# Hybrid attention, stick-breaking heads: running products less one meet differences of neighbouring value rows, in place of their differences meeting the rows

## The chip, the cores and the metric

The kernel runs as one program on one core of a Trainium2 chip. The metric is the device time of that core in microseconds (us), from one launch of the whole program. The engines are TensorE (PE, with its weight loads shown as PEld), VectorE (DVE), ScalarE (ACT), GpSimd (POOL) and SyncE (SP); each has its own instruction queue and they meet through semaphores. All times are of fp32 work unless a row says bf16.

## What is computed

The program runs two blocks one after the other. The first has two hybrid attention layers on 512 tokens of width 1024; the second (Hyena and windowed attention mixers, each with a mixture of experts) isn't touched. In a hybrid layer three kinds of heads share one input projection: four differential heads, eight stick-breaking heads and eight forgetting heads. The change is in the second kind:

```python
def stick_breaking_attention(q, k, v):
    scale = q.shape[-1] ** -0.5
    for i in range(seq // Q_BLOCK):              # four blocks of 128 queries
        z = jnp.einsum('bhqd,bhkd->bhqk', q[:, :, q0:q1], k[:, :, :q1]) * scale
        strict = pos[:q1][None, :] < pos[q0:q1][:, None]
        log_keep = jnp.where(strict, jax.nn.log_sigmoid(-z), 0.0)
        log_rest = lax.cumsum(log_keep, axis=3, reverse=True) - log_keep
        a = jnp.where(strict, jnp.exp(jax.nn.log_sigmoid(z) + log_rest), 0.0)
        outs.append(jnp.einsum('bhqk,bhkd->bhqd', a, v[:, :, :q1]))
```

With R[k] the product of sigmoid(-z) over all keys from k to the last of the block row (1 past the end, and masked keys count 1), the weight is a[k] = R[k+1] - R[k]. So the output, the sum of a[k] v[k], is also the sum of (R[k] - 1) (v[k-1] - v[k]), with zero for the row ahead of the first.

## The kernel before

The program is a chain of phases; at the end of each, PE, ACT and DVE meet (`end_phase`), and POOL clears that phase's semaphores. A hybrid layer has three: projection, attention, output. The attention phase is written out by hand, not scheduled: each engine has its own loop over 48 units, a unit being (kind, pair, i) with two heads in a pair (one differential head with its two maps) and i a block of 128 queries that meets (i + 1) x 128 keys. Kinds run 0, 1, 2 (differential, stick-breaking, forgetting), four pairs each, four blocks each. Unit u is worked in steps that run LAG = 3 units apart:

- **PE** (`pe_attn`), step s: the scores of unit s (L948, the masks by a bf16 matmul in L953, for kind 2 the forget bias in L951), then the transposes of the weights of unit s - 3 (L966), and at i = 0 the product with the value rows of the pair before (`pe_pv`, L983). Scores of s wait for the probabilities of s - 2, since there are two pairs of score banks. For kinds 1 and 2 the transposes of both heads use banks 4 and 5, so those of unit u wait until ACT has copied those of u - 1.
- **ACT** (`act_attn`), step s: the copy of the transposed weights of unit s - 3 out of PSUM (L1000), then for unit s the exponentials (L1016, kinds 0 and 2) or the sigmoid of the negated scores (L1010, kind 1).
- **DVE** (`dve_attn`), step s: the maxima of unit s (L1040, not for kind 1), then the weights of unit s - 1. For kind 1 these are two running products from the right, one per head (L1053), and one subtraction of neighbouring columns for both heads (L1056); for the other kinds they are small operations and scalings (L1060 to L1070). Once a pair, it reads the finished output of a pair out of PSUM (L1025, L1028).

POOL does nothing in the attention phase; in the projection phases it folds weights and inputs (L556). The weights of unit u lie in `P_SETS[u % 4]`, 516 columns wide, with column 512 set to 1.0 ahead of the loop (L1031), since the subtraction reads one column past the end. The value rows lie in `VN`, keys on the partitions, `VN[:, 4:8, :]` for kind 1.

Of the kernel before, what the change touches and what calls it, by code (L numbers as in the profile page):

```python
# [186 lines left out]
def build(nc, a, out):  # L187

    with ExitStack() as ctx:
# [177 lines left out]
        def dve_setup(A):  # L367
            nc.vector.memset(ONES, 1.0).then_inc(A.mark("a_ready"), 1)
            nc.vector.memset(MISC[:, 0:1], EPS).then_inc(A.mark(), 1)
            nc.vector.memset(MISC[:, 1:2], 1.0).then_inc(A.mark("b_ready"), 1)  # L370
            nc.vector.memset(MISC[:, 2:3], 0.0).then_inc(A.mark(), 1)
            for i, sem in enumerate(X_IN):
                A.e.wait_ge(S[sem], 16)
                x = XT[:, 2 * i + 1, :]
                tt(SQ[:, 2 * i + 1, :], x, x, ALU.mult).then_inc(A.mark("squares_v"), 1)
            A.e.wait_ge(S["const_in"], 48)
            nc.vector.tensor_copy(IDB, IDENT).then_inc(A.mark(), 1)
            end_phase(A)
# [594 lines left out]
        def pe_pv(A, hh):  # L973
            kind, pair = HEADS[hh]
            A.e.wait_ge(S["turned_out"], NQ * (hh + 1))
            if hh >= 2:
                A.e.wait_ge(S["o_out"], hh - 1)
            wt = weights_t(hh)
            wide = P if kind == 0 else 64
            for j in range(NQ):  # L980
                for c in range(P // wide):
                    col = pair * P + c * wide
                    m = mm(ps[c * wide:(c + 1) * wide, 6 + hh % 2, j * P:T], VN[:, kind * 4 + j, col:col + wide],  # L983
                           wt[:, c, j * 512 + j * P:(j + 1) * 512], start=(j == 0), stop=(j == NQ - 1))
            m.then_inc(A.mark("o_full"), 1)

        def act_attn(A):
            mxn = 0
            for s in range(len(UN) + LAG):
                if s >= LAG:  # L990
                    u = s - LAG
# [5 lines left out]
                    n, b = (1, 4 + u % 2) if kind == 0 else (2, 4)  # L997
                    dst = weights_t(hh).rearrange("p c (j q) -> p c j q", q=512)[:, :, 0:i + 1, i * P:(i + 1) * P]
                    src = ps[:, b:b + n, 0:(i + 1) * P].rearrange("p c (j q) -> p c j q", q=P)
                    act(dst, src, ACT.Copy).then_inc(A.mark("turned_out"), 1)  # L1000
                if s < len(UN):
                    kind, pair, i = UN[s]
                    kw = (i + 1) * P
# [16 lines left out]
        def dve_attn(A):  # L1020
# [6 lines left out]
                    g = GT[:, 4 * kind + pair, :]  # L1027
                    tt(g, ps[:, 6 + hh % 2, :], g, ALU.mult).then_inc(A.mark("o_out"), 1)  # L1028

            for pset in P_SETS:  # L1030
                nc.vector.memset(pset[:, :, 512:513], 1.0).then_inc(A.mark(), 1)  # L1031
            A.e.wait_ge(*A.last)
            for s in range(len(UN) + LAG + 1):
                if s < len(UN):
                    kind, pair, i = UN[s]
# [6 lines left out]
                if 1 <= s <= len(UN):  # L1042
# [7 lines left out]
                    if kind == 1:  # L1050
                        for c in range(2):
                            keep = pset[:, c, 512 - kw:512][:, ::-1]
                            nc.vector.tensor_tensor_scan(keep, keep, one_col.to_broadcast([P, kw]), 1.0, ALU.mult, ALU.mult)\  # L1053
                                .then_inc(A.mark(), 1)
                        A.e.wait_ge(*A.last)
                        tt(pset[:, :, 512 - kw:512], pset[:, :, 513 - kw:513], pset[:, :, 512 - kw:512], ALU.subtract)\  # L1056
                            .then_inc(A.mark("weights"), 1)
                    else:
                        p0, p1 = pset[:, 0, 0:kw], pset[:, 1, 0:kw]
                        nc.vector.reciprocal(inv, sums).then_inc(A.mark(), 1)  # L1060
# [2385 lines left out]
        def _(e):  # L3446
# [3 lines left out]
            for p in range(PHASES_TO_SWA + 3):  # L3450
                if p in (1, 1 + H_PHASES):
                    pool_hyb_proj(A, p // H_PHASES)
                if p == PHASES_TO_SWA - 3:
                    pool_ctx_b(A)
                if p == PHASES_TO_SWA - 2:
                    pool_first_gate(A)
                if p == PHASES_TO_SWA - 1:
                    pool_experts(A, MOES[0])
                clear_last_phase(A)
# [121 lines left out]
```

## Time and profile before

| | |
|---|---|
| median of 3 runs | 3177.88 us (3177.78 to 3178.67) |
| span of the profiled execution | 3177.3 us, 0.6 us below the median |
| PE, DVE, ACT, POOL busy, of the span | 95%, 47%, 23%, 11% |
| attention phase of the first layer | from 318.86 us |
| attention phase of the second layer | from 855.33 us |
| kind 1 in them, first scan to last subtraction | 358.66 to 398.78 us, 893.24 to 933.36 us |

The run's own time of the profiled execution isn't recorded beside its span, so the span is set against the median of the other runs. The shares are averages over phases of different limits: PE is busy 95% of the whole span, and yet in the attention phases it waits for other engines. What a change in attention is worth is read from the waits there, so the rows below are cut from those two phases, and from the projection phase where POOL and DVE work side by side. The busy time of a matmul group ends at a modelled point; where a gap of some tenths matters, start times are the better guide.

### The profile page before, as it was taken

How to read it: one execution, taken by the hardware profiler on the slowest of the kernel's cores; microseconds unless marked ns; L12 is line 12 of the kernel's file. 1: busy time of each engine (PE TensorE's matmuls, PEld its weight loads, DVE VectorE, ACT ScalarE, POOL GpSimd, SP SyncE). 2: the span in 40 equal slices, each digit the busy share in tenths (PEclk: the TensorE clock that was granted, in tenths of full speed). 3: DMA queues.
4: the chain of work that ended last, by engine and by line, in shares of the span. 5: the costliest groups of instructions: out<-in, count | busy, mean ns of one | idle time of the engine just before them, and what ended most of it. 6: DMA issues, size and time to landing. Idle time of an engine off the chain costs nothing.

```text
span 3177.3 us, 36092 instructions
## 1 busy us (share of the span) xinstructions
PE 3005.1 (95%) x14479; PEld 1659.0 (52%) x14479; DVE 1491.1 (47%) x2829; ACT 724.1 (23%) x1521; POOL 355.3 (11%) x218
## 2 busy tenths in 40 slices
PE   8999899998989899999999999999989887999998
PEld 5888443787744344446856533333345543444443
DVE  5994842998392434675575311211144753011112
ACT  1210542121262201111124201100015642111111
POOL 4553000655200000000001100000000000000000
PEclk9999999999999899999999899999999998999999
DMA  5452003456201222110412799999931003999997
GB/s 225 164 194 80 27 1 129 155 184 244 80 1 40 108 83 106 36 53 8 169 67 88 314 389 399 376 389 377 396 122 56 24 3 148 412 421 421 421 421 295
DMA packets 89896, 606.07 MB, mean 191 GB/s; under 512 B 10809, under 2 KB 11612, under 8 KB 19205
## 3 DMA queue, kind: packets, MB, share of 16 engines
q1 hardware_dynamic: 79776, 575.70, 45.4%
q0 software_dynamic: 4432, 15.73, 1.6%
q10 hardware_dynamic: 5524, 12.35, 1.2%
q8 instruction: 116, 1.90, 0.2%
q14 instruction: 48, 0.39, 0.0%
HBM read 592.73 MB, written 11.01 MB: 190 GB/s over the span
## 4 chain that ended last, share of the span: by engine, by line
PE 63%; DVE 7%; ACT 2%; issue 1%; another core or an unknown queue 0%; DVEq 0%; ACTq 0%; PEldq 0%
PE ps L1359 8%; PE ps L2763 7%; PE ps L2725 7%; PE ps L2776 4%; PE ps L2742 4%; PE ps L2806 4%; PE ps L1092 3%; PE ps L3056 2%; PE ps L2613 2%; PE ps L1457 2%; PE ps L2815 2%; PE ps L2529 2%; PE ps L2630 2%; PE ps L1697 2%; PE ps L3217 1%; PE ps L1509 1%
## 5 line engine op out<-in xcount | busy, mean ns | idle before, releaser
L611 PE MATMUL ps<-mem 128*128 128x256 f32 x1792 | 393.3, 381 | 13.2 <-DVE mem L641 10.8
L611 PEld LDWEIGHTS ps<-mem 128*128 128x128 f32 x1792 | 340.3, 191 | 65.5 <-DVE mem L641 14.4
L556 POOL TENSOR_TENSOR mem<-mem 128x512 f32<-128x512 f32 (+1 forms) x160 | 301.7, 1885 | 535.2 <-DVE mem L852 276.5
L754 DVE SCALAR_TENSOR_TENSOR mem<-mem 128x1024 f32<-128x1024 f32 x160 | 254.7, 1632 | 13.8 <-DMA mem<-in_ada_w 12.9
L1359 PE MATMUL ps<-mem 128*128 128x512 f32 (+1 forms) x768 | 254.7, 494 | 2.9 <-ACT mem L1200 2.9
L2763 PE MATMUL ps<-mem 128*64 128x512 f32 x1024 | 223.3, 594 | 0.0
L2725 PE MATMUL ps<-mem 128*64 128x512 f32 x1024 | 222.5, 592 | 0.7 <-ACT mem L2659 0.7
L1359 PEld LDWEIGHTS ps<-mem 128*128 128x128 f32 x768 | 147.5, 193 | 109.5 <-issue 98.3
L641 DVE TENSOR_TENSOR mem<-ps,mem 128x256 f32<-128x256 f32 x308 | 121.3, 418 | 111.9 <-PE ps L611 68.4
L1092 PE MATMUL ps<-mem 128*128 128x512 f32 x384 | 169.6, 597 | 1.8 <-DVEq L156 1.8
L2915 DVE TENSOR_TENSOR mem<-ps,mem 128x512 f32<-128x512 f32 x16 | 11.1, 691 | 314.1 <-PE ps L2725 314.1
L2763 PEld LDWEIGHTS ps<-mem 128*64 128x64 f32 x1024 | 72.2, 137 | 150.4 <-issue 150.4
L2725 PEld LDWEIGHTS ps<-mem 128*64 128x64 f32 x1024 | 74.2, 137 | 145.7 <-issue 144.8
L609 PE MATMUL ps<-mem 128*128 128x256 f32 x672 | 146.3, 379 | 1.0 <-POOL mem L556 1.0
L609 PEld LDWEIGHTS ps<-mem 128*128 128x128 f32 x672 | 127.6, 190 | 18.7 <-issue 1.4
L2913 DVE SCALAR_TENSOR_TENSOR mem<-ps,mem 128x512 f32<-128x512 f32 x16 | 12.0, 750 | 233.8 <-PE ps L2763 233.8
L2776 PE MATMUL ps<-mem 128*32 128x512 f32 x1024 | 118.0, 602 | 0.0
L1092 PEld LDWEIGHTS ps<-mem 128*128 128x128 f32 x384 | 71.5, 190 | 88.3 <-issue 85.6
L2742 PE MATMUL ps<-mem 128*64 128x512 f32 x512 | 113.4, 595 | 1.1 <-ACT mem L2865 1.1
L2806 PE MATMUL ps<-mem 128*64 128x512 f32 x512 | 113.4, 595 | 0.0
L1873 POOL TENSOR_TENSOR mem<-mem 128x512 f32<-128x512 f32 x8 | 10.1, 1265 | 849.5 <-ACT mem L1746 849.5
L948 PE MATMUL ps<-mem 64*128 64x128 f32 (+3 forms) x384 | 83.5, 514 | 21.4 <-ACT mem L1016 15.7
(420 smaller groups left out, 4156.9 us busy)
## 6 DMA issues: line engine op xcount, KB each, us to landing
mem<-in_moe_w SPq DMA_DIRECT2D x384, 1024.0 KB, 13.9
mem<-in_w_in SPq DMA_DIRECT2D x48, 1024.0 KB, 8.1
mem<-in_ada_w SPq DMA_DIRECT2D x48, 1024.0 KB, 5.0
mem<-in_hy_w_in SPq DMA_DIRECT2D x24, 1024.0 KB, 6.9
mem<-in_w_out SPq DMA_DIRECT2D x12, 1024.0 KB, 6.0
mem<-in_k_win_l SPq DMA_DIRECT2D x8, 1024.0 KB, 6.9
mem<-in_hy_w_out SPq DMA_DIRECT2D x8, 1024.0 KB, 5.0
mem<-in_sw_w_in SPq DMA_DIRECT2D x6, 1024.0 KB, 7.1
```

What stands on the lines that cost most here:

```text
L556: gp(out, x, y, op).then_inc(A.mark(sem), 1)
L609: m = mm(seven(l, unit), y[:, k, u * P:(u + 1) * P], x[:, k, :], start=(k == 0), stop=(k == 3))
L611: m = mm(seven(l, unit), x[:, k, :], y[:, k, :], start=(k == 0), stop=(k == 3))
L641: tt(out, seven(l, unit), x, ALU.add).then_inc(A.mark(sem), 1)
L754: stt(PRODUCT if again else w, w, 1.0, C_ROWS[:, z, :], ALU.mult, ALU.mult, accum_out=mod(layer, b // KD, b % KD, z))\
L1092: m = mm(ps[:, b, :], Wr[slot[n]][:, k, b * P:(b + 1) * P], GT[:, 4 * c + k, :], start=(n == 0 and k == 0), stop=(n == 2 and k == 3))
L1359: m = mm(ps[:, j % 4, 0:L], Wc[s][:, k, (j % 4) * P:(j % 4 + 1) * P], H[:, k, :], start=(k == 0), stop=(k == KD - 1))
L2725: m = mm(ps[64 * x:64 * x + 64, part, :], lat(k), w[x][:, k % 4, :], start=(k == 0), stop=(k == KD - 1))
L2742: m = mm(ps[64 * x:64 * x + 64, 7, :], m_.AT[:, k, :], w[x][:, k % 4, :], start=(k == 0), stop=(k == KD - 1))
L2763: m = mm(ps[64 * x:64 * x + 64, part, :], m_.XS[e // GROUP % 2][:, k, e % GROUP, 0:CAP_L], w[x][:, k % 4, :], start=(k == 0), stop=(k == K ...
L2776: m = mm(ps[32 * i:32 * i + CAP_C, 4, :], m_.XS[e // GROUP % 2][:, k, e % GROUP, CAP_L:], w[i][:, k % 4, :], start=(k == 0), stop=(k == KD ...
L2806: m = mm(ps[64 * x:64 * x + 64, 7, :], m_.AT[:, k, :], w[k // 4 * 2 + x][:, k % 4, :], start=(k == 0), stop=(k == KD - 1))
```

## The change

For kind 1 the weights that DVE leaves are now the running products themselves; the subtraction L1056 is gone, and with it the columns of ones. ACT, which copies the transposed weights out of PSUM anyway, takes one off each by a bias column of -1 (in place of `Copy`, `Identity` with that column; kinds 0 and 2 keep `Copy`). The value rows of kind 1 are turned in place into differences, previous row less this one, once a layer: ACT's queue sends two copies within SBUF, shifted by one row, into a free buffer (127 partitions of 8 KB, and the three rows that cross a block's edge), POOL clears the one row that has no predecessor, waits for both copies and makes four subtractions of 128x512. PE's first product of kind 1 waits for these four.

```diff
+            nc.vector.memset(MISC[:, 3:4], -1.0).then_inc(A.mark(), 1)
...
+            if (kind, pair) == (1, 0):
+                A.e.wait_ge(S["m_ready"], NQ)
...
+        STICK_V, V_BEFORE = VN[:, 4:8, :], v(RIGHT_ + 1024, 4, 512)
+        def pool_attn(A):
+            A.last, A.counts = None, {}
+            nc.gpsimd.memset(V_BEFORE[0:1, 0, :], 0.0).then_inc(A.mark(), 1)
+            A.e.wait_ge(*A.last)
+            A.e.wait_ge(S["const_in"], 32)
+            for t in range(NQ):
+                nc.gpsimd.tensor_tensor(STICK_V[:, t, :], V_BEFORE[:, t, :], STICK_V[:, t, :], ALU.subtract).then_inc(A.mark("m_ready"), 1)
+            A.last, A.counts = None, {}
...
         def act_attn(A):
+            A.e.dma_start(V_BEFORE[1:P], STICK_V[0:P - 1]).then_inc(S["const_in"], 16)
+            A.e.dma_start(V_BEFORE[0:1, 1:NQ, :], STICK_V[P - 1:P, 0:NQ - 1, :]).then_inc(S["const_in"], 16)
...
-                    act(dst, src, ACT.Copy).then_inc(A.mark("turned_out"), 1)
+                    if kind == 1:
+                        act(dst, src, ACT.Identity, bias=MISC[:, 3:4]).then_inc(A.mark("turned_out"), 1)
+                    else:
+                        act(dst, src, ACT.Copy).then_inc(A.mark("turned_out"), 1)
...
-            for pset in P_SETS:
-                nc.vector.memset(pset[:, :, 512:513], 1.0).then_inc(A.mark(), 1)
-            A.e.wait_ge(*A.last)
...
-                                .then_inc(A.mark(), 1)
-                        A.e.wait_ge(*A.last)
-                        tt(pset[:, :, 512 - kw:512], pset[:, :, 513 - kw:513], pset[:, :, 512 - kw:512], ALU.subtract)\
-                            .then_inc(A.mark("weights"), 1)
+                                .then_inc(A.mark("weights" if c else None), 1)
...
+                if p in (2, 2 + H_PHASES):
+                    pool_attn(A)
```

On DVE, at the first pair of kind 1 in the first layer, the order of instructions before is this (a scan stands in these listings as SCALAR_TENSOR_TENSOR; L1053 is the scans, L1056 the subtraction, L1025 the reading of a finished output):

```order
L1053 SCALAR_TENSOR_TENSOR mem<-mem 128x128 x2
L1056 TENSOR_TENSOR mem<-mem 128x2x128
L1025 COPY mem<-ps 128x512
L1053 SCALAR_TENSOR_TENSOR mem<-mem 128x256 x2
L1056 TENSOR_TENSOR mem<-mem 128x2x256
L1053 SCALAR_TENSOR_TENSOR mem<-mem 128x384 x2
L1056 TENSOR_TENSOR mem<-mem 128x2x384
```

and now, at the same place (L1070 is the scans, L1045 the reading):

```order
L1070 SCALAR_TENSOR_TENSOR mem<-mem 128x128 x2
L1045 COPY mem<-ps 128x512
L1070 SCALAR_TENSOR_TENSOR mem<-mem 128x256 x2
L1070 SCALAR_TENSOR_TENSOR mem<-mem 128x384 x2
L1070 SCALAR_TENSOR_TENSOR mem<-mem 128x512 x2
```

The scans follow each other directly; no other DVE instruction has moved. On POOL, between the projection and the attention phase of the first layer, stood before (L556 is the folding, ISA the clearing of semaphores at a phase's end):

```order
L556 TENSOR_TENSOR mem<-mem 128x1024 x4
L556 TENSOR_TENSOR mem<-mem 128x512 x8
L167 ISA x3
L556 TENSOR_TENSOR mem<-mem 128x1024 x4
L556 TENSOR_TENSOR mem<-mem 128x512 x8
```

and now:

```order
L557 TENSOR_TENSOR mem<-mem 128x1024 x4
L557 TENSOR_TENSOR mem<-mem 128x512 x8
L167 ISA
L995 MEMSET mem 1x512
L999 TENSOR_TENSOR mem<-mem 128x512 x4
L167 ISA x2
```

The new POOL work stands at the head of the attention phase, after the projection's semaphores are cleared, so its four subtractions run while DVE and PE are in kind 0. ACT has its two copies at the same place, ahead of its first exponential, and the number of activation table loads is the same in both programs (35).

## Rows read from the trace of the kernel before

**Rows 1.** The core: span in us and mean granted TensorE clock.
```profile
core 0: 3177.3 us, clock 0.978
```
**Rows 2.** Stretches, a head pair of kind 1 each: length, busy per engine, PEclk, DMA share.
```profile
core 0: us, PE busy (x) PEld busy (x) DVE busy (x) ACT busy (x) POOL busy (x), PEclk, DMA share, GB/s
369.10:378.93 9.83, 8.63 (x60) 4.80 (x61) 9.69 (x14) 5.09 (x8) 0.00 (x0) 1.00 0.00 0
...
903.68:913.51 9.83, 8.63 (x60) 4.79 (x61) 9.69 (x14) 5.09 (x8) 0.00 (x0) 1.00 0.00 0
```
**Rows 3.** The same stretch, instructions of L1056 alone: length, DVE busy.
```profile
369.10:378.93 9.83, 3.30 (x4) 1.00 0.00 0
```
**Rows 4.** PE in order of time: start, us, line, tiles [idle before and its releaser].
```profile
369.10 1.06 PE L966 MATMUL ps<-mem 128*128 128x128 f32 x8 [1.08 <-DVE mem L1056]
...
377.44 0.29 PE L953 MATMUL ps<-mem 128*128 128x128 bf16 x2
378.93 1.07 PE L966 MATMUL ps<-mem 128*128 128x128 f32 x8 [1.20 <-DVE mem L1056]
...
380.99 0.29 PE L953 MATMUL ps<-mem 128*128 128x128 bf16 x2
381.11 0.44 PE L966 MATMUL ps<-mem 128*128 128x128 f32 x2
```
**Rows 5.** ACT in order of time, the copy that Rows 4's last transposes follow.
```profile
380.03 1.02 ACT L1000 ACTIVATE mem<-ps 128x1024 f32<-128x1024 f32 x1 [2.03 <-PE ps L966]
```
**Rows 6.** All engines in order of time, where kind 2 begins.
```profile
397.55 1.23 DVE L1056 TENSOR_TENSOR mem<-mem 128x1024 f32<-128x1024 f32 x1
...
399.47 0.48 ACT L1016 ACTIVATE mem<-ps,mem 128x256 f32<-128x256 f32 x1 [1.13 <-DVE mem L1040]
...
400.54 0.70 PE L948 MATMUL ps<-mem 64*128 64x512 f32 x2 [0.52 <-ACT mem L1016]
```
**Rows 7.** ACT groups: line, shapes, count | busy us, mean ns | idle before.
```profile
L1333 ACT ACTIVATE mem<-ps,mem 128x512 f32<-128x512 f32 x24 | 16.4, 687 | 135.4 <-PE ps L1359 133.0 <-DVE mem L1432 1.7 <-DVE mem L1424 0.8
...
L1000 ACT ACTIVATE mem<-ps 128x512 f32<-128x512 f32 x24 | 14.3, 597 | 21.8 <-PE ps L966 21.8
```
**Rows 8.** ACT before its first exponential, and issue of one DMA from ACT's queue.
```profile
856.65 1.28 ACT L1016 ACT_TABLE_LOAD   x1 [1.41 <-DVE mem L1040]
...
11.93 0.46 ACTq L777 DMA_DIRECT2D mem<-in_k_rope  x1
```
**Rows 9.** DMA issues from 316 to 330 us: count, KB each, us to landing.
```profile
mem<-in_w_out SPq DMA_DIRECT2D x2, 1024.0 KB, 5.9
```
**Rows 10.** POOL groups over the whole span: the mean of one.
```profile
L1873 POOL TENSOR_TENSOR mem<-mem 128x512 f32<-128x512 f32 x8 | 10.1, 1265 | 849.5 <-ACT mem L1746 849.5
```
**Rows 11.** PE in order of time, the first product with value rows of kind 1.
```profile
371.64 2.38 PE L983 MATMUL ps<-mem 128*64 128x512 f32 x16
```
**Rows 12.** DVE, then POOL, in order of time in the first projection phase.
```profile
109.14 1.22 DVE L754 SCALAR_TENSOR_TENSOR mem<-mem 128x1024 f32<-128x1024 f32 x1
...
110.29 2.28 DVE L754 SCALAR_TENSOR_TENSOR mem<-mem 128x1024 f32<-128x1024 f32 x1
...
110.14 7.18 POOL L556 TENSOR_TENSOR mem<-mem 128x512 f32<-128x512 f32 x4 [6.72 <-PE ps L611]
```
**Rows 13.** DVE groups in one head of kind 0, 872.33 to 880.95 us.
```profile
L1067 DVE SCALAR_TENSOR_TENSOR mem<-mem 128x384 f32<-128x384 f32 (+3 forms) x4 | 2.2, 551 | 0.1
L1065 DVE TENSOR_SCALAR mem<-mem 128x384 f32<-128x384 f32 (+3 forms) x4 | 1.5, 386 | 0.1
...
L1063 DVE TENSOR_TENSOR mem<-mem 128x1 f32<-128x1 f32 x4 | 0.6, 158 | 0.1
```
**Rows 14.** DVE's waits in kind 0: 326 to 337 us, then 863 to 870 us.
```profile
L1040 DVE TENSOR_REDUCE mem<-ps 128x2 f32<-128x1024 f32 (+3 forms) x5 | 4.5, 901 | 1.5 <-PE ps L953 1.5
...
L1040 DVE TENSOR_REDUCE mem<-ps 128x2 f32<-128x1024 f32 (+3 forms) x4 | 3.3, 819 | 0.2 <-PE ps L953 0.2
```
**Rows 15.** Stretches, phase start to a matmul of the first kind-1 pair, each layer.
```profile
318.86:358.68 39.82, 33.22 (x168) 16.93 (x168) 32.56 (x87) 25.73 (x82) 0.00 (x0) 0.83 0.12 50
855.33:893.26 37.93, 30.47 (x168) 15.71 (x168) 32.31 (x87) 25.73 (x82) 0.00 (x0) 0.91 0.13 53
```

## The prediction

> **What bounds the kernel now.** I read the span first [rows 1], then the stretches inside the attention phases, then PE's waits there, and last what stands beside them on DVE and ACT. The span is 3177.3 us and the median 3177.88, so 0.6 us lies around the profiled span; I take that 0.6 as unchanged, and subtract gains from the median.
>
> In kind 1 a pair takes 9.83 us in either layer, and DVE is busy 9.69 of them, PE 8.63, ACT 5.09 [rows 2]. The reader should see that DVE has no room and PE has. PE's wait is always at one place, the eight transposes of the longest block: 1.08 us in the first pair, 1.20 in the second, with L1056 named as the releaser [rows 4]; the third pair repeats the second, and the second layer repeats the first. These idle times run from a modelled end. By starts, the mask matmul L953 hands on 0.12 us after it began (380.99 to 381.11), so the transposes at 378.93 could have begun at 377.56: the real wait is 1.37 us, and 0.17 more than shown also in the first pair, 1.25 [rows 4]. The fourth pair doesn't wait there. Its delay shows when kind 2 begins: the maxima on DVE stand behind the last subtraction (397.55, 1.23 us), ACT waits 1.13 us for them, and PE 0.52 us for ACT [rows 6].
>
> **The change part by part.** *The subtraction goes.* Per pair four instructions, 3.30 us of DVE [rows 3], so DVE would need about 6.5 of 9.83 us, and PE's 9.83 - 1.37 = 8.46 us sets the pair. DVE then has nearly 2 us of room and can't be late again at these transposes. Gain per layer: 1.25 + 1.37 + 1.37 at the transposes and 0.52 at the entry into kind 2, 4.51 us. What comes after, kind 2 and the output phase, waits for PE or starts from it and moves up as a whole. The ones in column 512 (four tiny memsets) ran while DVE waited for the first scores: nothing. The one new memset at the program's start runs while the input is on its way: nothing.
>
> *ACT's copy takes a bias column.* 128x512 out of PSUM is 597 ns in L1000 and 687 ns in L1333, an Identity with a bias column: 0.09 us a copy [rows 7]. ACT has room, but PE waits for single copies: one begins at 380.03 and lasts 1.02, so ends at 381.05, and the next transposes start at 381.11, just when PE was ready anyway [rows 4, 5]. That cover is exactly used up. Copies and scores both grow with the block, so the other long blocks are as tight. I count nine transposes in a layer that follow a copy so closely, and a tenth copy that stands ahead of the table load at the entry into kind 2: 10 x 0.09 = 0.9 us. Bounds: none of the 16 on the path (0) and all (1.4). Table loads: 35 before and after, nothing.
>
> So one layer gains 4.51 - 0.9 = 3.6, both 7.2 us, if the new work at the head of the phase costs nothing.
>
> *Two copies within SBUF.* ACT issues them where it idles 1.41 us ahead of its first exponential, at 0.46 us each [rows 8]: 0.92, hidden. They are queued behind the two 1 MB loads that SP sent just before, which took 5.9 us [rows 9]; another 1 MB at that pace lands 6 to 9 us into the phase. POOL's four subtractions, 1.27 us each when undisturbed [rows 10], then take 5 us or more and end some 15 us into the phase. PE needs them at 371.64, 52.8 us into it [rows 11]. Its new wait is free with over 35 us to spare; only the products and all later transposes are queued behind it.
>
> *POOL beside DVE.* This is the term I weigh most. In the projection phase DVE's L754 takes 1.22 us alone and 2.28 us while POOL subtracts; the four POOL instructions beside it take 7.18 in place of about 5 [rows 10, 12]. So one POOL instruction can hold up one DVE instruction by up to 1.06 us, four by 4.2 us a layer. Below nothing isn't possible: no DVE work goes. DVE is held only when it wants to start an instruction of that sort. In a kind-0 head of 8.62 us the scalings and the small product of SBUF operands are 2.2 + 1.5 + 0.6 = 4.3 us, half [rows 13]; the maxima read PSUM. Half of 4.2 is 2.1 us of delay in each layer. In the first layer this falls where DVE waits 1.5 us for a slow PE anyway, in the second where it waits 0.2 us [rows 14]: 0.6 and 1.9 reach the end, 2.5 together. Ends: 0, and 2 x 4.2 - 1.7 = 6.7 us. Whether L1065, a scaling with one SBUF operand, is held at all no row shows; without it 2.8 of 8.62 us are exposed, 1.4 of delay, all hidden in the first layer, 1.2 in the second. I keep it in, since it is nearest to L754 (fp32, SBUF to SBUF).
>
> The Trainium skill, "SBUF — State Buffer", section "Who interferes with whom", says that an instruction with two SBUF inputs, and a tensor_scalar in its two-port mode, fight with GpSimd for one pair of ports, that the second to come stops until the first has ended, and that a reduction never does. The wait of 1.06 us above is such a stop by its numbers; for the tensor_scalar no run here shows it. By that rule 2.5 us are lost, and 1.2 if the tensor_scalar were free of it.
>
> Sum: 7.2 - 2.5 = 4.7 us, 3177.9 - 4.7 = **3173.2 us**.
>
> **The rivals.** *POOL disturbs little.* If the copies land so that POOL falls into DVE's waits, or only L1067 is held, 0 to 1.2 us are lost: 3170.7 to 3171.9. For it: DVE's waits in the first layer [rows 14]. Against it: in the second layer DVE has none. If in addition ACT's bias lay off the path, the gain would be 9.0: 3168.9.
>
> *POOL disturbs fully.* Each of the four holds DVE for 1.06 us in both layers: 6.7 lost, gain 0.5, 3177.4. For it: with POOL running back to back, DVE's long L754 was held each time [rows 12]. Against it: half of DVE's kind-0 time isn't of that sort.
>
> *The change doesn't take the wait away.* The transposes would then wait for ACT's slower copies, not DVE, for all of the 1.37 us. That needs a copy 1.3 us longer; a bias column is 0.09 [rows 7]. The time would be 3177.9 or a little more. Very unlikely.
>
> *Slower: half clock.* Both attention phases open after an idle PE, and part of kind 0 runs at the lower of TensorE's two clocks, 1.2 GHz. The same 168 matmuls took 39.82 us at a mean clock of 0.83 in the first layer and 37.93 at 0.91 in the second [rows 15]. The shares put 13.5 and 6.8 us at half clock, so 6.7 us more of it cost 1.89 us, 0.28 us each. If POOL's hold on DVE starves PE and the clock stays low, the gain of 4.7 is eaten at 17 us more of half clock over both layers, and the loss passes 0.2% at 40 us more. Kind 0 to its end in both layers would be 57 us more, 16 us: 3189. Against it: in both layers the clock came back within kind 0, since it is 1.00 in kind 1 [rows 2].
>
> **How the numbers follow.** Chances: the forecast with losses of 1.3 to 5 us, 0.62; little disturbed, 0.22; fully disturbed or no wait gone, 0.12; half clock to 3184 and above, 0.04. The range leaves out the half clock and the outer parts of both neighbours: 3169.9 (between a gain of 7.2 and 9.0) to 3177.0 (close to full disturbance). 0.2% is 6.4 us, about what a measurement of this kernel can tell from no change; that puts the border at 3171.5, which only the little disturbed case reaches. Faster 0.23, within 0.2% 0.72, slower 0.05.
>
> **What would show it.** In the profile after: pairs of kind 1 at 8.7 us, PE's wait at the eight transposes gone from DVE and some hundredths after each ACT copy; copies in kind 1 at 0.69 us for 128x512; no 1.13 us wait on ACT at the entry into kind 2. POOL at 6 to 9 us into each attention phase, four subtractions of 1.3 to 2 us, and next to them DVE's L1067 or L1065 up to 1.06 us longer than before; kind 0 about 0.6 us longer in the first layer and 1.9 in the second. The prediction is wrong if kind 0 is unchanged (then about 3170.7), if pairs of kind 1 stay above 9 us, or if the low clock lasts longer in either phase.

## The result, and the profile after

The changed kernel takes 3228.29 us (median of 4 runs, 3227.81 to 3228.89) beside 3178.28 us for the kernel before: ratio 1.0155, 95% interval 1.0143 to 1.0166. The forecast was 3173.2, within 3169.9 to 3177.0. So the change costs 50 us where I expected a gain of 4.7.

The span [rows 1] is now

```profile
core 0: 3226.6 us, clock 0.971
```

49.3 us more. Look first where the phase opens [rows 8]. ACT in order of time, with ACTq its instruction queue, first layer, then second:

```profile
319.65 1.24 ACTq L1004 DMA_DIRECT2D mem<-mem  x1
320.91 19.74 ACTq L1005 DMA_DIRECT2D mem<-mem  x1
340.69 1.28 ACT L1036 ACT_TABLE_LOAD   x1 [21.14 <-issue]
```
```profile
883.12 0.69 ACTq L1004 DMA_DIRECT2D mem<-mem  x1
883.84 20.81 ACTq L1005 DMA_DIRECT2D mem<-mem  x1
904.68 1.28 ACT L1036 ACT_TABLE_LOAD   x1 [21.66 <-issue]
```

L1004 is the copy of 127 rows, L1005 the one of the three edge rows, 6 KB. ACT's queue sits in the issue of the small copy for 19.74 and 20.81 us; before, ACT idled 1.41 us here in either layer. Everything that follows the exponentials waits with it. PE and DVE, first layer:

```profile
342.84 1.65 PE L949 MATMUL ps<-mem 64*128 64x384 f32 x4 [21.65 <-ACT mem L1036]
```
```profile
342.82 0.17 DVE L1074 RECIPROCAL mem<-mem 128x2 f32<-128x2 f32 x1 [20.90 <-ACT mem L1036]
```

Why the issue takes so long shows in the stretches after it (length, busy per engine, PEclk, DMA share, GB/s):

```profile
320.00:324.00 4.00, 1.19 (x12) 0.53 (x8) 1.12 (x2) 0.00 (x0) 0.52 (x1) 0.91 1.02 422
328.00:332.00 4.00, 0.00 (x0) 0.00 (x0) 0.00 (x0) 0.00 (x0) 0.00 (x0) 0.50 0.06 27
```

While the two loads of `w_out` come in, all 16 DMA engines are busy and move 422 GB/s. Then the share is 0.06, one engine of sixteen, and 27 GB/s: the 127 rows go over a single DMA engine. At that pace 1 MB takes 38 us, by my estimate. PE meanwhile is idle and its granted clock is 0.50 (1.2 GHz). POOL's wait shows when the copy has landed, 46 us into the phase where I had written 6 to 9 [rows 9]; beside it stands DVE:

```profile
365.97 5.38 POOL L999 TENSOR_TENSOR mem<-mem 128x512 f32<-128x512 f32 x4 [45.38 <-DMA mem<-mem]
```
```profile
366.15 1.31 DVE L1079 TENSOR_SCALAR mem<-mem 128x384 f32<-128x384 f32 x1
367.50 1.50 DVE L1081 SCALAR_TENSOR_TENSOR mem<-mem 128x384 f32<-128x384 f32 x1
369.44 0.70 DVE L1077 TENSOR_TENSOR mem<-mem 128x1 f32<-128x1 f32 x1
370.18 1.45 DVE L1079 TENSOR_SCALAR mem<-mem 128x512 f32<-128x512 f32 x1
378.06 0.42 DVE L1079 TENSOR_SCALAR mem<-mem 128x384 f32<-128x384 f32 x1
378.52 0.62 DVE L1081 SCALAR_TENSOR_TENSOR mem<-mem 128x384 f32<-128x384 f32 x1
379.54 0.16 DVE L1077 TENSOR_TENSOR mem<-mem 128x1 f32<-128x1 f32 x1
379.73 0.49 DVE L1079 TENSOR_SCALAR mem<-mem 128x512 f32<-128x512 f32 x1
```

The last four rows are the same operations undisturbed. Four instructions beside POOL are longer by 0.89, 0.88, 0.54 and 0.96, together 3.3 us. PE starves, and its granted clock goes down once more, to 0.81 in the second of these stretches:

```profile
368.00:372.00 4.00, 2.01 (x13) 0.84 (x11) 3.90 (x6) 1.19 (x5) 3.35 (x3) 1.00 0.00 0
372.00:376.00 4.00, 2.44 (x9) 0.79 (x10) 3.82 (x11) 1.96 (x6) 0.00 (x0) 0.81 0.02 4
```

What the change was made for does happen. The pairs of kind 1 [rows 2] take 8.77 us in both layers, where they took 9.83:

```profile
400.60:409.37 8.77, 8.77 (x63) 4.81 (x61) 6.63 (x9) 5.44 (x9) 0.00 (x0) 1.00 0.01 2
964.18:972.95 8.77, 8.77 (x62) 4.80 (x61) 6.63 (x9) 5.45 (x9) 0.00 (x0) 1.00 0.00 0
```

PE shows no idle time in them any more, and the eight transposes [rows 4] start 0.22 us after the mask matmul, where 0.12 was the least before:

```profile
400.38 0.28 PE L954 MATMUL ps<-mem 128*128 128x128 bf16 x2
400.60 1.10 PE L967 MATMUL ps<-mem 128*128 128x128 f32 x8
```

ACT's copies carry the bias at the price of [rows 7]:

```profile
L1018 ACT ACTIVATE mem<-ps,mem 128x512 f32<-128x512 f32 x4 | 2.7, 687 | 5.9 <-PE ps L967 5.9
```

At the entry into kind 2 [rows 6] ACT no longer waits for the maxima, and PE's matmul has no wait ahead of it:

```profile
419.13 0.48 ACT L1036 ACTIVATE mem<-ps,mem 128x256 f32<-128x256 f32 x1
...
420.77 0.70 PE L949 MATMUL ps<-mem 64*128 64x512 f32 x2
```

To see where the 49.3 us come from I cut the span at starts of PE instructions. "Head" runs from the phase's first score matmul to the first head's product with its value rows, "middle" from there to the product of the last pair of kind 1, all in us:

| | before | after | difference |
|---|---|---|---|
| start to first attention phase | 318.86 | 319.63 | +0.8 |
| first layer, head | 17.29 | 35.87 | +18.6 |
| first layer, middle | 66.33 | 67.21 | +0.9 |
| first layer, kind 2 to the output phase | 39.22 | 39.22 | 0 |
| output phase and second projection | 413.63 | 421.18 | +7.5 |
| second layer, head | 15.40 | 36.15 | +20.8 |
| second layer, middle | 66.34 | 66.99 | +0.6 |
| second layer, kind 2 to the output phase | 39.22 | 39.22 | 0 |
| the rest | 2201.01 | 2201.13 | +0.1 |

The two heads are 39.3 of the 49.3. The middle hides two terms, the gain in kind 1 and POOL beside DVE. And 7.5 us are lost in a stretch where nothing was changed. The experiments take these apart. In the tables of the experiments "head" and "middle" are measured in the same way, and in both layers. They come from one profiled execution of each kernel.

### The profile page after: what moved, and what is told of

The parts are those of the page before. It is cut to its first block, busy times and chain, and to the rows that moved or that the text cites. A ratio compares the mean times of both kernels' runs of the same rounds, so it can differ in the third digit from the quotient of the medians.

```text
span 3226.6 us, 36067 instructions
## 1 busy us (share of the span) xinstructions
PE 3013.6 (93%) x14479; PEld 1664.3 (52%) x14479; DVE 1480.8 (46%) x2790; ACT 727.1 (23%) x1521; POOL 364.0 (11%) x228
## 4 chain that ended last, share of the span: by engine, by line
PE 63%; DVE 6%; ACT 2%; issue 1%; ACTq 1%; another core or an unknown queue 0%; DVEq 0%; PEldq 0%
PE ps L1373 8%; PE ps L2777 7%; PE ps L2739 7%; PE ps L2790 4%; PE ps L2756 3%; PE ps L2820 3%; PE ps L1106 3%; PE ps L3070 2%; PE ps L2627 2%; PE ps L2829 2%; PE ps L2543 2%; PE ps L1471 2%; PE ps L2644 2%; PE ps L1711 2%; PE ps L3231 1%; PE ps L1523 1%
## 5 line engine op out<-in xcount | busy, mean ns | idle before, releaser
L612 PEld LDWEIGHTS ps<-mem 128*128 128x128 f32 x1792 | 341.4, 191 | 70.0 <-DVE mem L642 19.8
L755 DVE SCALAR_TENSOR_TENSOR mem<-mem 128x1024 f32<-128x1024 f32 x160 | 261.0, 1671 | 13.7 <-DMA mem<-in_ada_w 13.4
```

Source lines behind the costliest of these rows:

```text
L612: m = mm(seven(l, unit), x[:, k, :], y[:, k, :], start=(k == 0), stop=(k == 3))
L755: stt(PRODUCT if again else w, w, 1.0, C_ROWS[:, z, :], ALU.mult, ALU.mult, accum_out=mod(layer, b // KD, b % KD, z))\
```

## The experiments

The theory that the trace suggests: the 127-row copy lies on one DMA engine, ACT is held in whatever it issues next behind it, and that is the loss; POOL and the bias are terms beside it. The rivals: copies within SBUF are slow as such, the one-partition copy is the slow one, or the loss comes from POOL and the low clock. All copies on ACT's or POOL's queue move the same rows. Where "before" is given without a ratio it is the run beside on the same chip; on the chips of these runs the kernel before took 3175.2 to 3184.4 us, so differences under 3 us are read from the traces.

**Another cut of the rows.**

```diff
-            A.e.dma_start(V_BEFORE[1:P], STICK_V[0:P - 1]).then_inc(S["const_in"], 16)
+            A.e.dma_start(V_BEFORE[1:113], STICK_V[0:112]).then_inc(S["const_in"], 16)
+            A.e.dma_start(V_BEFORE[113:P], STICK_V[112:P - 1]).then_inc(S["const_in"], 16)
```

> The 127-row copy is cut into 112 rows and 15 rows; the third copy (three rows' edge) and everything else stay. Theory (one DMA engine of 16 carries all 127 rows, since 127 has no divisor up to 16, and ACT is held in its next issue behind it): 112 rows go over 16 engines and 15 rows over 15, the copies land within 10 us of the phase's start in place of 46, ACT's three issues take some 0.5 to 1.3 us each in place of 1.2 and 19.7 to 20.8, the first exponential comes at most 2 us later than before, and the time falls from 3228 to between 3170 and 3182 (3178.3 before, minus 7.2 for the removed subtractions, plus 2.5 for POOL beside DVE, plus up to 2 for a third issue in both layers, and up to 7 either way in the second projection phase, where DVE and POOL meet otherwise). Rival (copies within SBUF are slow as such, whatever their shape): ACT is still held some 20 us and the time stays within 3215 to 3230.

Measured: 3187.56 us, ratio to before 1.0025 (1.0016 to 1.0035). ACT's three issues, and the landings of 112 rows (896 KB) and 15 rows (120 KB), the last column in us:

```profile
319.88 0.63 ACTq L1004 DMA_DIRECT2D mem<-mem  x1
320.53 1.39 ACTq L1005 DMA_DIRECT2D mem<-mem  x1
321.95 0.56 ACTq L1006 DMA_DIRECT2D mem<-mem  x1
322.54 1.28 ACT L1037 ACT_TABLE_LOAD   x1 [2.76 <-issue]
```
```profile
mem<-mem ACTq DMA_DIRECT2D x1, 896.0 KB, 10.8
mem<-mem ACTq DMA_DIRECT2D x1, 120.0 KB, 10.7
```

The hold is gone, and with it 41 us. Copies within SBUF are not slow as such: the same bytes land in 10.8 us when the rows can be shared out. The time is still 5.6 us above the range; the trace has the stretch between the attention phases at 420.93 us, and that needs an explanation of its own ("A stretch that nobody touched", below).

**Another order, and another queue.** The same two copies, first with the edge ahead of the 127 rows, then uncut from POOL's queue:

```diff
-            A.e.dma_start(V_BEFORE[1:P], STICK_V[0:P - 1]).then_inc(S["const_in"], 16)
             A.e.dma_start(V_BEFORE[0:1, 1:NQ, :], STICK_V[P - 1:P, 0:NQ - 1, :]).then_inc(S["const_in"], 16)
+            A.e.dma_start(V_BEFORE[1:P], STICK_V[0:P - 1]).then_inc(S["const_in"], 16)
```

> The two copies of ACT change places: the one-partition edge first, the 127 rows second. Theory (an issue is held behind a long copy on one DMA engine): both issues take about 1 us each, ACT is free, PE starts within 2 us of before, the 127 rows still land about 46 us into the phase, POOL subtracts 46 to 52 us into it, just ahead of PE's need at 52.8; the time is between 3170 and 3186. Rival (the one-partition copy itself is slow to issue): ACT is held some 20 us in that copy, the time stays at 3225 to 3230.

> Both copies, uncut, are issued by POOL from its own queue in place of ACT. Theory (ACT held by the second issue): ACT and PE start as before whatever the copies take; if they land 46 us into the phase POOL is ready just in time; 3168 to 3182. Rival (the loss sits in POOL's subtractions beside DVE or in the low clock of kind 0 that they cause, not in ACT's hold): the loss stays above 20 us, 3200 or more.

Measured: 3182.63 us (ratio 1.0012, 1.0002 to 1.0021) and 3179.77 us (1.0001, 0.9991 to 1.0011). ACT and POOL with the edge first:

```profile
319.38 0.64 ACTq L1004 DMA_DIRECT2D mem<-mem  x1
320.05 1.17 ACTq L1005 DMA_DIRECT2D mem<-mem  x1
321.25 1.28 ACT L1036 ACT_TABLE_LOAD   x1 [1.97 <-issue]
```
```profile
365.22 6.56 POOL L999 TENSOR_TENSOR mem<-mem 128x512 f32<-128x512 f32 x4 [44.90 <-DMA mem<-mem]
```

One line moved takes away 46 us. The copy is as slow as ever and lands 46 us into the phase, but nothing is queued behind it. POOL is done at 371.78, 52.4 us into the phase, and that is a little too late for PE's first product of kind 1:

```profile
371.93 2.37 PE L986 MATMUL ps<-mem 128*64 128x512 f32 x16 [0.66 <-ACT mem L1018]
```

The row names ACT, but the copy of ACT that this product needs had ended at 370.38, and POOL 0.15 us before the product starts; so the 0.66 us are a wait for POOL. The second layer has the same, 0.65. So the loss is the hold: the small copy costs nothing, and the late landing 0.7 us a layer. From POOL's queue the same uncut 127 rows land in 9.7 us:

```profile
mem<-mem POOLq DMA_DIRECT2D x1, 1016.0 KB, 9.7
```

**The hold alone.** The kernel before, plus only the two copies, POOL waiting for them:

```diff
+            A.e.dma_start(V_BEFORE[1:P], STICK_V[0:P - 1]).then_inc(S["const_in"], 16)
+            A.e.dma_start(V_BEFORE[0:1, 1:NQ, :], STICK_V[P - 1:P, 0:NQ - 1, :]).then_inc(S["const_in"], 16)
```

> The kernel before, with the two copies of the change on ACT's queue and POOL waiting for them, and nothing else of the change: DVE still subtracts, nobody uses what is copied. Theory (ACT's hold is the loss): 3178 plus 2 x 20.6 us, minus up to 2 for a phase that starts in better clock, plus 0 to 7 for the second projection phase: 3217 to 3227. Rival (the loss comes from the subtractions or from the products that wait for them): 3178 to 3185.

Measured: 3224.15 us, ratio 1.0138 (1.0123 to 1.0154). Heads 35.53 and 36.10 us in place of 17.29 and 15.40, middles 66.34 and 66.36, unchanged, and the stretch between at 421.27. With the subtractions of both kinds as before, two copies that nobody reads make most of the loss, 44.8 of some 50 us.

**What the hold scales with.** Three cuts that stay, all or in part, on one DMA engine. First two copies of 127 rows with half the bytes each:

```diff
-            A.e.dma_start(V_BEFORE[1:P], STICK_V[0:P - 1]).then_inc(S["const_in"], 16)
+            A.e.dma_start(V_BEFORE[1:P, 0:2], STICK_V[0:P - 1, 0:2]).then_inc(S["const_in"], 16)
+            A.e.dma_start(V_BEFORE[1:P, 2:4], STICK_V[0:P - 1, 2:4]).then_inc(S["const_in"], 16)
```

> The 127-row copy is cut into two copies of 127 rows with half the bytes each, both on ACT's queue, then the edge. Both still lie on one DMA engine. Theory A (an issue is held only when more than about half a megabyte is outstanding on the one engine: ACT was held 19.7 us, and the engine moves 27 GB/s, so 0.53 MB had gone by then): the second issue goes at once, the third is held some 20 us, as the second was, and the time stays at 3222 to 3230. Theory B (an issue is held until the copy ahead of it has been taken up whole): the second and the third are held about 19 us each or the last one half of it, PE starts 30 to 40 us late, 3245 to 3270.

Measured: 3247.31 us in one run. Neither theory's numbers fit well: the second issue is held 11.3 us, the third 19.8, ACT starts 32.6 us after idling began.

```profile
320.32 1.24 ACTq L1004 DMA_DIRECT2D mem<-mem  x1
321.59 11.31 ACTq L1005 DMA_DIRECT2D mem<-mem  x1
332.93 19.84 ACTq L1006 DMA_DIRECT2D mem<-mem  x1
352.80 1.28 ACT L1037 ACT_TABLE_LOAD   x1 [32.58 <-issue]
```

The second layer has 12.1 and 19.8. So smaller copies on the same engine are worse, and theory A is out. Then 67 rows and 60, and 97 and 30 (67 and 97 are primes):

```diff
+            A.e.dma_start(V_BEFORE[1:68], STICK_V[0:67]).then_inc(S["const_in"], 16)
+            A.e.dma_start(V_BEFORE[68:P], STICK_V[67:P - 1]).then_inc(S["const_in"], 16)
```

> The 127 rows as 67 rows (a prime, so on one DMA engine if only a divisor of the row count can share it out) and 60 rows, both on ACT's queue, then the edge. When ACT's held issue was let go, 0.675 MB or 82 rows of 8 KB were still to land in the changed kernel, 0.37 to 0.39 MB or 90 to 95 rows of 4 KB with the copy in two halves. Rows theory (an issue is held until no more than some 80 to 95 rows of the copy ahead are outstanding): 67 rows never hold anybody, each issue takes 0.5 to 1.4 us, PE starts at most 2.5 us later than before. Bytes theory (0.55 MB ahead; an issue is held until 0.37 MB or less are outstanding): the second issue is held 7 us or more. In both the 67 rows land some 25 us into the phase, at 27 GB/s, the 60 rows sooner.

> As the run with 67 and 60 rows, with 97 rows (prime) and 30. Rows theory: 2 to 15 of the 97 rows must have gone before the second issue is let go, at 0.30 us a row from some 4 to 6 us into the phase: a hold of 4 to 10 us in the second issue, PE 3 to 9 us late, in both layers. Bytes theory: the hold is 14 us or more (0.79 MB ahead, 0.37 may stay). If the hold belongs to any copy on one engine, whatever its length, it is near 20 us.

Measured, one run each: 3193.42 us and 3214.73, beside 3183.45 for before. ACT's issues with 67 and 60, then with 97 and 30:

```profile
318.94 1.25 ACTq L1004 DMA_DIRECT2D mem<-mem  x1
320.22 0.91 ACTq L1005 DMA_DIRECT2D mem<-mem  x1
321.16 1.27 ACTq L1006 DMA_DIRECT2D mem<-mem  x1
322.46 1.28 ACT L1037 ACT_TABLE_LOAD   x1 [3.63 <-issue]
```
```profile
319.50 1.25 ACTq L1004 DMA_DIRECT2D mem<-mem  x1
320.79 12.27 ACTq L1005 DMA_DIRECT2D mem<-mem  x1
```

67 rows (0.55 MB) hold nobody (ACT idles 3.6 us for three issues), though they too lie on one engine: from 327 to 347 us the DMA share is 0.06 to 0.07 in most stretches of 2 us. 97 rows hold for 12.3 us (12.0 in the second layer), 127 for 19.7. The half copy of 127 rows, 0.52 MB and so no more bytes than the 67 rows, held for 11.3. So more than the bytes ahead counts, and the rows ahead fit. When ACT was let go, 82 rows were still to land in the changed kernel (24.9 us at 27 GB/s), 78 with 97 rows ahead (23.6 us), and 90 to 95 rows of 4 KB with the halves. In bytes these are 0.67, 0.64 and 0.37 to 0.39 MB, which no single number of bytes fits. For 97 rows the 12.3 us lie between the two theories' numbers, 4 to 10 and 14 or more; mine was too low, since the loads of `w_out` kept the engines until some 325 us, and only then does the copy go at its full pace. That an issue is let go at some 80 to 95 outstanding rows fits all four; that it is exactly a number of rows isn't shown.

**The terms of the sum.** Without copies and POOL's subtractions; then also without the bias column; then with POOL's subtractions but no copies:

```diff
-                    if kind == 1:
-                        act(dst, src, ACT.Identity, bias=MISC[:, 3:4]).then_inc(A.mark("turned_out"), 1)
-                    else:
-                        act(dst, src, ACT.Copy).then_inc(A.mark("turned_out"), 1)
+                    act(dst, src, ACT.Copy).then_inc(A.mark("turned_out"), 1)
```

> Leaves out the two copies and POOL's four subtractions in both layers (the products of kind 1 meet plain value rows); DVE is without its subtractions and ACT's copies carry the bias, as in the changed kernel. This prices the rest of the change alone. By the prediction's terms: 4.51 us a layer gained and 0.9 lost to the bias, 7.2 in both, 3171.1; with the bias wholly on the path (1.4 a layer) 3172.1, with none of it 3169.3. If the loss had nothing to do with the copies and subtractions the time would be near 3228. The second projection phase may add up to 7 us either way.

> As the run without copies and subtractions, and ACT's copies of kind 1 without the bias column as well (the differences and the minus one are left out). Prices the bias: by the prediction 0.9 us a layer, so the second attention phase takes 116.5 us in place of 117.41, and the gain over before is 4.5 us in place of 3.55. If the bias costs nothing on the path, 117.4; if all 16 copies are on it, 116.0.

> The changed kernel without its two copies: POOL's four subtractions run at the very head of the attention phase, 0 to 6 us into it, against what stands in the buffer (the copies are what is left out). This prices POOL beside DVE by itself, over the run without copies and subtractions (3172.9). By the runs with an issue order or queue changed: 2.5 to 2.7 us a layer, 3178. By the prediction's term: 0.6 and 1.9 us, 3175.4. If DVE waits for ACT and PE anyway at the head of the phase: under 1 us a layer, 3173 to 3175.

| | time, ratio | heads | middles |
|---|---|---|---|
| before | 3179.09 to 3179.84 | 17.29, 15.40 | 66.33, 66.34 |
| no copies, no subtractions | 3172.87, 0.9980 (0.9971 to 0.9990) | 15.41, 15.41 | 62.79, 62.78 |
| no bias either | 3169.84, 0.9968 (0.9956 to 0.9980) | 16.11, 15.40 | 61.87, 61.89 |
| no copies, POOL at the phase's start | 3180.84, 1.0006 (0.9997 to 1.0015) | 16.68, 17.96 | 62.77, 62.77 |

The middles say it to a tenth: DVE's subtraction was worth 4.45 us a layer (66.34 - 61.89; forecast 4.51), the bias costs 0.89 to 0.92 (forecast 0.9). Stretches of one pair each, without and with the bias:

```profile
905.14:913.64 8.50, 8.50 (x62) 4.80 (x60) 6.63 (x9) 5.09 (x9) 0.00 (x0) 1.00 0.00 0
```
```profile
907.74:916.50 8.76, 8.76 (x62) 4.80 (x60) 6.64 (x9) 5.44 (x9) 0.00 (x0) 1.00 0.00 0
```

Without the bias the first attention phase took 117.18 us and the second 119.23, where I had expected 116.5; the 2.7 us more lie in kind 2, at a lower clock (below), and not in the bias.

The heads are a poor measure, since they vary from 15.4 to 17.4 us with the clock at which the phase opens, in kernels that don't differ there: 15.40 us at a mean clock of 0.78 and 17.29 at 0.61 in the kernel before. POOL at the phase's start came to 3180.84 us, above all three times that I had expected, and most of that can't be put down to POOL: it holds two DVE instructions, for 0.94 and 0.96 us, the middles don't move, and the heads of 16.68 and 17.96 are 1.3 and 2.6 longer than without POOL, which is within their spread or little outside it.

So I read the price of POOL's four subtractions from the middles, over the 62.79 us without them. It depends on where they fall. From POOL's queue, some 11 to 17 us into the phase, it is 1.0 and 1.2 us in the two layers, with an unknown part in the heads. With the edge first, against the first pair of kind 1, it is 2.0 in both, of which 1.2 is PE's wait for scans that DVE finishes late and 0.7 the late landing. In the midst of kind 0 it is more: 4.4 and 4.2 in the changed kernel, 3.7 and 4.2 with 67 rows ahead, 4.5 and 4.4 with 97.

**A stretch that nobody touched.** From the first output phase to the second attention phase the kernel before took 413.6 us, every other kernel here 414 to 422. In the trace the two part company some 20 us after POOL begins to fold in the second projection phase. POOL there, before and after (the phase is 21.0 us later in the second):

```profile
578.04 2.62 POOL L556 TENSOR_TENSOR mem<-mem 128x512 f32<-128x512 f32 x2 [0.17 <-POOL mem L556]
581.09 4.29 POOL L556 TENSOR_TENSOR mem<-mem 128x512 f32<-128x512 f32 x2 [0.43 <-POOL mem L556]
```
```profile
599.05 6.24 POOL L557 TENSOR_TENSOR mem<-mem 128x512 f32<-128x512 f32 x4 [0.17 <-POOL mem L557]
```

Before, DVE's L754 had begun at 580.84, ahead of POOL, and took 1.21 us; after, POOL was first and DVE's L755 at 601.84 took 2.32. From there on DVE falls behind, its long instructions come to 3.36 us, and the loads that wait for it come later. So I tried to delay POOL there by itself, in the kernel before:

```diff
+            if l:
+                nc.gpsimd.memset(MISC[:, 12:13], 0.0).then_inc(S["pool_step"], 1)
+                nc.gpsimd.memset(MISC[:, 13:14], 0.0).then_inc(S["pool_step"], 1)
```

> The kernel before with nothing of the change, but with two tiny POOL memsets (128x1) ahead of POOL's folding in the second projection phase, which start it some 0.2 to 0.5 us later there. It asks whether the stretch from the first output phase to the second attention phase, 413.6 us before and 415 to 421 in every changed kernel so far, is set by which of DVE and POOL starts first by chance. Chance: the stretch becomes 415 to 421 us too, with the time up by as much, 3181 to 3187. Rival (something that the change does carries over into the second projection phase): the stretch stays within 413 to 414.5, the time within 3177 to 3181.

> The kernel before once more, unchanged, for a second profile. If the stretch between the two attention phases is chance from one execution to the next, it is no longer 413.6 us but up to 421; if it belongs to the program, 413 to 414.5. The attention phases should take 122.8 and 121.0 us again, the first one up to 2 less if its clock comes back sooner.

Measured: with the two memsets 3184.64 us, ratio 1.0012 (1.0003 to 1.0022), the stretch 418.86; POOL now goes through as after the change:

```profile
577.46 6.22 POOL L556 TENSOR_TENSOR mem<-mem 128x512 f32<-128x512 f32 x4 [0.17 <-POOL mem L556]
```

The memsets, 0.1 us each, didn't delay POOL against DVE: the second of these subtractions starts 1.46 us ahead of DVE's instruction, where it was 1.45 before and 1.44 after the change. The two come so close together that some hundredths of a us decide who is first, and with the memsets it was POOL.

The kernel before once more: 3179.60 us, ratio 0.9998 (0.9989 to 1.0008), the stretch 415.02, with DVE first as in its first profile. Its runs lie between 3176.1 and 3183.9. Over all 16 profiles here the order goes with the length: in the five where DVE is first (both of the kernel before, no copies and no subtractions, no bias either, POOL's queue) the stretch takes 413.6 to 415.5 us, in the eleven where POOL is first 417.3 to 421.6. So nothing of the change itself is needed for 4 to 5 of the 7.5 us, and an execution of the same program differs by 1.4 us there. That the changed kernel had 421 in its one profile is of this kind; why it is 421 and not 418 isn't settled. By my estimate from these lengths it is an uncertainty of some +-4 us on any forecast for this kernel that shifts POOL against DVE, and none of my cases had it.

The second profile of the kernel before shows another such term. Its attention phases took 124.09 and 124.16 us, not the 122.8 and 121.0 that I expected: kind 2 took 41.95 us in both layers in place of 39.22, with a granted clock of 0.75 and 0.73 in its last 13 us, where the first profile had 1.00 throughout. Of the 32 attention phases profiled here five have 41.9 to 42.0 us there, two 40.9 and the others 39.2, in kernels that don't differ in kind 2. So whole times, and whole phases, carry 2.7 us that the change doesn't decide; the middles don't.

**A version that keeps the gain.** Copies from POOL's queue, and the differences by columns, one head pair at a time, each subtraction started in that pair of kind 1, where DVE has room:

```diff
+            for pair in range(NQ):
+                A.e.wait_ge(S["weights"], 4 * NQ + NQ * pair + 1)
+                at = slice(pair * P, (pair + 1) * P)
+                nc.gpsimd.tensor_tensor(STICK_V[:, :, at], V_BEFORE[:, :, at], STICK_V[:, :, at], ALU.subtract).then_inc(A.mark("m_ready"), 1)
...
-            if (kind, pair) == (1, 0):
-                A.e.wait_ge(S["m_ready"], NQ)
+            if kind == 1:
+                A.e.wait_ge(S["m_ready"], pair + 1)
```

> The copies are issued by POOL, as in the run with POOL's queue, and the differences are taken column by column: for each head pair of kind 1 one POOL subtraction of 128x(4x128), started when DVE has scanned that pair's first block, so in kind 1, where DVE now has over 2 us of room in a pair, in place of four in kind 0. PE waits for one of them before each pair's products. Theory (the price of POOL is its hold on DVE, 2.5 to 2.7 us a layer while DVE has no room): both attention phases together take 235 to 238 us (before 243.8, without copies and subtractions 234.8), time 3172 to 3178. Rival (a hold on DVE's scans reaches PE just as well in kind 1): 239 to 241 us, 3178 to 3182, as in the run with POOL's queue.

> The version with column-wise differences in kind 1 and copies from POOL's queue once more, for a second profile and a narrower interval. Attention phases 117.4 to 119.4 and 117.4 us, as in its first profile (119.40, 117.38). The stretch between them was 417.3; if it belongs to the program it is 417 to 418 again, if it is chance, anything from 413 to 421. Time 3175 to 3180.

Measured: 3177.62 us, ratio 0.9992 (0.9983 to 1.0001), and again 3177.89, 0.9993 (0.9984 to 1.0002). Middles 62.78 and 62.76 us, in the second profile 62.78 and 62.79: POOL costs nothing any more. DVE is held there too (1.40 us for the scan of 128x256 at 903.98, beside POOL at 903.56), but it has the room, and PE stays full:

```profile
903.11:911.88 8.77, 8.77 (x63) 4.81 (x61) 8.21 (x12) 5.44 (x9) 2.07 (x2) 1.00 0.01 2
```

The attention phases take 119.40 and 117.38 us, then 119.30 and 117.79, in place of 122.84 and 120.96, or 124.09 and 124.16. The middles alone are 3.6 us shorter in every layer of every profile, 7.1 for both, what the prediction's 7.2 stood for. The whole gains only 1.8 and 2.0 us beside before; the stretch between, with POOL first in both profiles, was 417.3 and 419.2, and takes most of the rest. Two intervals that reach just past 1 don't prove a faster kernel; the gain in the middles is plain.

## Why the prediction was wrong, step by step

**What bounds the kernel, and the subtraction's worth: right.** Pairs of 8.77 us for a forecast of 8.7; 4.45 us a layer for a forecast of 4.51. Reading the wait from starts, not from modelled ends [rows 4], was what made the number.

**The bias column: right.** 0.9 us a layer, as forecast, within bounds from 0 to 1.4.

**"Two copies within SBUF": the step that failed.** Three things in it were wrong. I took the pace of another transfer [rows 9], 1 MB with 128 rows, for one with 127 rows. I took the price of an issue from a queue on which no such copy stood ahead [rows 8]: 0.46 us, where the second issue took 19.74 and 20.81. And I said that the copy had 35 us to spare before PE needs it, which looked at who waits for the data and not at what is queued behind the issue on ACT: my own list of things queued named PE's products and left out ACT's exponentials. The landing at 46 us in place of 6 to 9 cost little by itself, 0.7 us a layer in the run with the edge first; the hold cost 18.6 and 20.8 us.

What the trace shows, one busy DMA engine and 27 GB/s, is what the Trainium skill, "DMA: Bandwidth & Descriptors", section "Why a DMA increments its semaphore by 16 and not by 1", gives a rule for: the number of engines is the largest up to 16 that divides the slowest dimension on both sides, and it names 127 partitions as a case of one engine. The trace agrees (share 0.06). It also says that POOL's queue can treat such a copy otherwise; the landing in 9.7 us agrees. Which rule bears on an added transfer was to be looked up for its very shape; I hadn't. That an issue is held behind such a copy is known here only from the runs.

**POOL beside DVE: the mechanism right, the term mis-sized.** DVE's instructions are held beside POOL as I had it. But the term was 2.5 us for both layers, with 6.7 as its upper end, and in the changed kernel it is 8.6: 4.4 and 4.2 (67.21 and 66.99 against 62.79 and 62.78). There four DVE instructions are held for 3.3 us in the first layer, PE starves and its clock falls once more, which the term left out; and the late copy had moved POOL into the midst of kind 0. A further step is that 1.5 us of the delay vanish in DVE's waits in the first layer. No run shows that: from POOL's queue, where POOL ran nearest to the place of the forecast, the middles pay about the same, 1.0 and 1.2. The heads are too unsteady to say more. The tensor_scalar, of which I said that no row shows whether it is held, is held for 0.89 to 0.96 us, as the Trainium skill, "SBUF — State Buffer", section "Who interferes with whom", has it for the two-port mode.

**The rivals.** "Slower: half clock" had the sign, and was given 0.04. Its mechanism, a low clock from POOL's hold on DVE, wasn't the cause: the kernel before with the two copies and no subtraction on POOL loses 44.8 us, and the clock is at 0.50 while PE idles for ACT. The case that happened, an issuing engine that is held by its own transfer, stood among no rival. Every rival asked what POOL or DVE would do; none asked what the new DMA does to the engine that issues it.

**Nothing for the stretch between.** +7.5 us there wasn't in the sum; the range of 7 us left no room for it either. Without the hold the time would still have lain above the range of 3177.0: the edge first, POOL's queue and the cut into 112 and 15 rows came to 3182.63, 3179.77 and 3187.56 us.

## What to carry to other kernels

Cost a new transfer by its own shape, above all by its number of rows (127 rows moved at 27 GB/s here, loads of 128 rows at 422), and then ask what the issuing engine has to do next: put a copy that may be slow last on its queue, or on the queue of an engine that idles. A test that costs one moved line, the order of two issues, tells a slow transfer from a held engine. And where two engines hold each other back, as DVE and POOL do in the projection phases here, a difference of hundredths of a us in who comes first can go with 5 us of time, so read a small change in its own stretch of the trace and not in the total.

## What the runs showed of the hardware that I had not expected

- One DMA engine moves 27 GB/s within SBUF; 1 MB in 127 rows lands 46 us into the phase from ACT's queue, 9.7 us after its issue from POOL's.
- A further issue on ACT's queue is held behind a copy on one DMA engine: not at all behind 67 rows of 8 KB, 12.3 and 12.0 us behind 97, 19.7 and 20.8 behind 127, and 11.3 and 12.1 behind 127 rows of half the length. It is held even if it is itself 6 KB.
- DVE's tensor_scalar (0.42 to 1.31 us for 128x384), its scalar_tensor_tensor (0.62 to 1.50) and even a tensor_tensor of one column (0.16 to 0.70) are held while POOL subtracts; the maxima from PSUM are not.
- Who of DVE and POOL starts first at one place of the second projection phase goes with the length of the stretch around it: 413.6 to 415.5 us with DVE first, 417.3 to 421.6 with POOL first. With two memsets of one column on POOL added to the kernel before, POOL was first, and the stretch took 418.9 us.
